# FFN input product of a hybrid decoder layer: the weights become the stationary operand, the tokens move

## The chip, the cores and the metric

The kernel runs on one core of one Trainium2 chip. The time is the device time of one execution in microseconds (us), the median of the runs. PE is TensorE (PEld its weight loads), ACT ScalarE, DVE VectorE, POOL GpSimd, SP the queue that issues the DMAs.

## The reference, cut to what matters

256 tokens of width 2048 pass one layer: gated token mixers, a cross-attention on memory tokens, and a convolution-gated FFN, each between RMS norms. Everything is float32. The change is in the FFN's input:

```
h = rmsnorm(x, g_ffn_pre)                  # (256, 2048)
a = h @ w_ffn_in                           # (256, 2 * 5632)
ap = pad(a, two rows of zeros in front)    # along the tokens
c = conv_b + sum over k of ap[k : k + 256] * conv_w[k],  k = 0, 1, 2
gate, up = c[:, :5632], c[:, 5632:]
y = (gelu(gate) * up) @ w_ffn_out
```

## The kernel before, in words

**Products.** Every large product is made of three: activations and weights are each split into a high part rounded to `F32R` and the float32 remainder (low part, also `F32R`), and hi·hi, hi·lo and lo·hi are summed in PSUM. Activations lie turned (channels on partitions, tokens along the row) in `actA`, `actB`, `gT`, `lat`, with index 0 for the high and 1 for the low part. 

**Units.** Weights are handled in units `v`, numbered through the kernel. A unit is 256 rows (two k-tiles of 128) by 512 columns. SP loads two units per DMA pair into `raw` (four slots, `load`, L303), after DVE has finished with the slot (`lo_done`). ACT rounds a unit into `whi` (`hi_at`, L925; four slots, so it waits for `w_used` of the unit four back), DVE subtracts to get `wlo` (`lo_at`, L1351), PE uses it (`unit`, L459, which calls `half`, L445, once for each half of 128 tokens). `half` loads the 128 tokens' block of `actA` as the stationary operand and streams 512 weight columns past it, three times for each k-tile (L454, L455, L456), into `acc[t]`. So a unit is 12 matmuls of 512 columns. After `unit` the result stands with tokens on partitions.

**FFN input.** `ffn_turn(i, first)` exists on PE (L845), ACT (L1279) and DVE (L1715), with the same steps k = 0 to 15 on each: k = 0 to 7 give 512 gate columns, k = 8 to 15 the 512 up columns that belong to them. Turn 0 is written out, turns 1 to 10 (`NF` = 11) are a loop. ACT takes each result from PSUM into `a_sb` at k = 7 and 15, and scales each token by its `rstd` there (`evac`, L939). The convolution runs along the tokens, so they must lie along the row: PE turns the block back with 8 transposes (`a_fill`, L833) at k = 9 for the gate and at k = 1 of the next turn for the up part (for the last turn in `fout`, L881). DVE's `conv` (L1679) reads the transposed block in PSUM: per 256 channels two `tensor_scalar` (L1684) and four `scalar_tensor_tensor` (L1687, L1691), at k = 9 and 11 for the gate, at k = 1 and 3 of the next turn for up (`up_conv`, L1695, which also multiplies by the gelu'd gate). ACT applies gelu at k = 13 and rounds the product into `gT` at k = 3 and 5 (`up_hi`, L1273); DVE makes its low part at k = 4 and 6 (`up_lo`, L1704). 

**What sets the order.** Each engine runs its own list, written out by hand; semaphores are the only link. On ACT and DVE the unit of weights for step k comes first, then that step's job. `fout` (24 steps for each of four blocks of 512 output columns) follows with the same scheme.

In the grouped pooling product, early in the kernel, there already are matmuls of the other kind (L595 to L597): a 128 x 128 block of weights is stationary and 256 tokens move.

```
pe.matmul(dst, wh, dh, start=(c == 0), stop=False)
pe.matmul(dst, wl, dh, start=False, stop=False)
mm = pe.matmul(dst, wh, dl, start=False, stop=(c == 1))
```

Of the kernel before, what the change touches and what calls it, by code (L numbers as in the profile page):

```python
# [22 lines left out]
ALU = mybir.AluOpType  # L23
# [6 lines left out]
P = 128  # L30
# [13 lines left out]
def hybrid_layer(nc, a, out, x3_spill):  # L44
# [41 lines left out]
    U_MQ = U_MKV + 2 * ND  # L86
    U_MO = U_MQ + ND
    U_FIN = U_MO + ND
    U_FOUT = U_FIN + 2 * NF


    T_X, T_Q, T_C, T_D, T_Y, T_O = 0, 8, 10, 12, 16, 20
# [32 lines left out]
    def sb(scope, name, shape, dt=F32):  # L125
        return scope.enter_context(nc.sbuf_tensor(name, shape, dt))

    def sem(name):
        return ctx.enter_context(nc.semaphore(name))
# [69 lines left out]
    mixmem.close()  # L199
    ffn = ExitStack()  # L200
    gT = sb(ffn, "gT", [P, 2, KF, S], F32R)
    a_sb = sb(ffn, "a_sb", [P, 2, TT, NC])
    cg = sb(ffn, "cg", [P, 4, S])
    cu = sb(ffn, "cu", [P, 4, S])
    ffn.close()
# [5 lines left out]
    ccol = cols[:, 0:8 * KF].rearrange("p (c f) -> p c f", c=4)  # L211
    gcol = cols[:, 8 * KF:8 * KF + NG]
    gpost = memv[:, 0, :]
    gpost3 = a_sb[:, :, :, :].rearrange("p a t n -> p (a t n)")
    mq_sb = bufY[:, :, 0:NC]
    mv_sb = bufY[:, :, NC:2 * NC]
    mp_sb = bufY[:, :, 2 * NC:2 * NC + S]
# [1 line left out]
    mqT = kch[:, :, :].rearrange("p t n -> p (t n)").rearrange("p (d s) -> p d s", s=S)  # L219


    bank = [ctx.enter_context(nc.psum_tensor(f"bank{i}", [P, 512], F32)) for i in range(8)]
    acc = bank[0:2]
    tr = bank[2:4]
    sc = bank[4:6]
    at = bank[6:8]
    four = bank[2:4] + bank[6:8]


    w_loaded = [sem(f"w_loaded{s}") for s in range(RAW_SLOTS)]  # L230
# [20 lines left out]
        "mv_ok", "m_filled", "m_max", "m_nmax", "m_exp", "m_rsum", "m_norm"))  # L251
    mpT_filled, mpT_out = sem("mpT_filled"), sem("mpT_out")
    spill, x3_in, stored = sem("spill"), sem("x3_in"), sem("stored")
    ga_filled, ua_filled, conv_step, gconv, uconv, gelu_ok, f_mul, f_hi, f_lo = (sem(n) for n in (
        "ga_filled", "ua_filled", "conv_step", "gconv", "uconv", "gelu_ok", "f_mul", "f_hi", "f_lo"))

    X3_ORDER = ((0, 0), (1, 0), (0, 1), (1, 1), (2, 0), (2, 1), (3, 0), (3, 1))

# [5 lines left out]
    def normed(n, t=TT - 1):  # L264

        return n + 1 + (t if n in (N_Y2, N_Y3) else 0) + (1 if n > N_Y2 else 0)
# [177 lines left out]
    def _(pe):  # L444
# [385 lines left out]
                x3_fill(k - 5)  # L830


        def a_fill(m, i, banks, done):  # L833
            for t in range(TT):
                pe.wait_ge(acc_out[t], U_FIN + 2 * i + m + 1)
            if m == 1 or not isinstance(i, int) or i > 0:
                pe.wait_ge(gconv, 2 * i + 2 * m)
            for b in range(2):
                for j in range(2):
                    for t in range(TT):  # L840
                        mm = pe.transpose(banks[b][:, j * S + t * P:j * S + (t + 1) * P],  # L841
                                          a_sb[:, m, t, (2 * b + j) * P:(2 * b + j + 1) * P], ident[:, :])
                mm.then_inc(done, 1)

        def ffn_turn(i, first):  # L845
            for k in range(4 if first else 0, 16):
                if first and k in (4, 6):
                    pe.wait_ge(t_out, T_X3 + k + 2)
                unit(V_FIN + 16 * i + k, k, lhsA, (2 * (k % 8), 2 * (k % 8) + 1), NC, U_FIN + 2 * i + k // 8,
                     k % 8 == 0, k % 8 == 7)  # L850
                if first and k == 4:
                    x3_fill(6)
                    x3_fill(7)
                if k == 1 and not first:
                    a_fill(1, i - 1, at, ua_filled)
                if k == 9:
                    a_fill(0, i, sc, ga_filled)

        for t in range(TT):
            for k in range(4):  # L860
# [20 lines left out]
        def fout(n, first, units=24):  # L881
            k0 = 0
            for k in range(units):
                kc = (2, 1, 2, 2, 2, 2)[k % 6]
                if first and k0 <= 4 * (NF - 1) < k0 + kc:
                    pe.wait_ge(f_lo, 2 * NF)
                unit(V_FOUT + 24 * n + k, k, lhsG, range(k0, k0 + kc), NC, U_FOUT + n, k == 0, k == 23)
                k0 += kc
                if first and k == 1:
                    a_fill(1, NF - 1, at, ua_filled)  # L890

        pe.wait_ge(f_lo, 2 * NF - 2)
        fout(0, True)
        with pe.Fori(1, ND - 1) as n:
            fout(n, False)
# [12 lines left out]
    def _(act):  # L908
# [370 lines left out]
        def ffn_turn(i, first):  # L1279
            for k in range(16):  # L1280
                if first and k == 4:
                    x3_split(6)
                    x3_split(7)
                if k % 8 == 7:
                    m = k // 8
                    evac(U_FIN + 2 * i + m, V_FIN + 16 * i + k, [a_sb[:, m, t, :] for t in range(TT)], N_X3)
                if first and k == 6:
                    root(N_X3)
                hi_at(V_FIN, i, 16, k)
                if first and k == 6:  # L1290
                    act.wait_ge(res_done, 16)
                    act.dma_start(x3_spill.rearrange("(t p) d -> p t d", p=P), bufX[:, :, :]).then_inc(spill, 16)
                if first and k in (2, 3):
                    x3_square(k + 2)
                if first and k == 4:
                    x3_square(6)
                    x3_square(7)
                if not first and k in (3, 5):
                    up_hi(i - 1, k // 4)
                if k == 13:  # L1300
                    act.wait_ge(gconv, 2 * i + 2)
                    g = cg[:, :, :].rearrange("p f s -> p (f s)")
                    act.activation(g, g, ACT.Gelu_apprx_tanh).then_inc(gelu_ok, 1)
# [6 lines left out]
        def fout(n, first):  # L1310
            for k in range(24):
                if k == 23:
                    branch_out(U_FOUT, n, V_FOUT + 24 * n + 23, chunk(y3, n), N_Y3)
                hi_at(V_FOUT, n, 24, k)
                if first and k == 0:
                    act.wait_ge(w_used, V_FOUT)
                    act.dma_start(x3[:, :, :], x3_spill.rearrange("(t p) d -> p t d", p=P)).then_inc(x3_in, 16)
                if first and k in (3, 5):
                    up_hi(NF - 1, k // 4)
                if first and k == 6:  # L1320
                    act.wait_ge(ua_filled, 2 * NF)
                    act.dma_start(gpost3, a["g_ffn_post"].broadcast_to([P, D])).then_inc(gpost_in, 16)

        fout(0, True)
# [14 lines left out]
    def _(dve):  # L1339
# [338 lines left out]

        def conv(src, dst, col, first_step, done):  # L1679

            tile = [(src[:, j * S:(j + 1) * S], dst[:, j, :],
                     [ccol[:, c, bass.ds(col + j, 1)] for c in range(4)]) for j in range(2)]
            for x, y, w in tile:
                dve.tensor_scalar(y, x, w[2], w[3], ALU.mult, ALU.add).then_inc(conv_step, 1)  # L1684
            for j, (x, y, w) in enumerate(tile):
                dve.wait_ge(conv_step, first_step + j + 1)
                dve.scalar_tensor_tensor(out=y[:, 1:S], in0=x[:, 0:S - 1], scalar=w[1], in1=y[:, 1:S],  # L1687
                                         op0=ALU.mult, op1=ALU.add).then_inc(conv_step, 1)
            for j, (x, y, w) in enumerate(tile):
                dve.wait_ge(conv_step, first_step + j + 3)  # L1690
                last = dve.scalar_tensor_tensor(out=y[:, 2:S], in0=x[:, 0:S - 2], scalar=w[0], in1=y[:, 2:S],  # L1691
                                                op0=ALU.mult, op1=ALU.add)
            last.then_inc(done, 1)

        def up_conv(i, b):  # L1695

            u = cu[:, 2 * b:2 * b + 2, :]
            dve.wait_ge(ua_filled, 2 * i + b + 1)
            dve.wait_ge(gelu_ok, i + 1)
            conv(at[b], u, 4 * i + KF + 2 * b, 16 * i + 8 + 4 * b, uconv)  # L1700
            dve.wait_ge(uconv, 2 * i + b + 1)
            dve.tensor_tensor(u, u, cg[:, 2 * b:2 * b + 2, :], ALU.mult).then_inc(f_mul, 1)

# [3 lines left out]
            dve.tensor_tensor(g[1], cu[:, 2 * b:2 * b + 2, :], f32(g[0]), ALU.subtract).then_inc(f_lo, 1)  # L1707

        def up_job(i, k):
            if k in (1, 3):  # L1710
                up_conv(i, k // 2)
            if k in (4, 6):
                up_lo(i, k // 2 - 2)

        def ffn_turn(i, first):  # L1715
            for k in range(16):
                if first and k == 1:
                    x3_residual(3, 0)
                    x3_residual(3, 1)
                if first and k == 4:  # L1720
                    x3_split(6)
                    x3_split(7)
                if first and k == 6:
                    norm(N_X3, 8)
                lo_at(V_FIN, i, 16, k)
                if not first:
                    up_job(i - 1, k)
                if k in (9, 11):
                    b = k // 2 - 4
                    dve.wait_ge(ga_filled, 2 * i + b + 1)  # L1730
                    conv(sc[b], cg[:, 2 * b:2 * b + 2, :], 4 * i + 2 * b, 16 * i + 4 * b, gconv)

        ffn_turn(0, True)
        with dve.Fori(1, NF) as i:
            ffn_turn(i, False)

# [56 lines left out]
```

## Time and profile before

| | |
|---|---|
| median of 3 runs | 1823.71 us (1823.45 to 1824.02) |
| span of the profiled execution | 1822.3 us (its own time is not given apart from its span) |
| PE busy | 1810.9 us, 99% of the span |
| DVE, ACT busy | 1016.6 us (56%), 927.7 us (51%) |
| granted TensorE clock | mean 0.999 |
| DMA queues' share of 16 engines | 53.1% and 1.6% |

The span runs from the first to the last instruction. A matmul's duration in the rows reaches to its modelled end and overlaps the next one; what a matmul costs in a stream is the distance from its start to the next one's start. Weight loads (PEld) overlap matmuls. FFN input lasts from about 1054 to 1574 us, the FFN output product from there to the end.

### The profile page before, as it was taken

To read this page: it belongs to the slowest core of one execution; us is meant where nothing else is said; L and a number is where in the kernel's file an instruction comes from. 1 tells how busy PE (TensorE), PEld (TensorE's weight loads), DVE (VectorE), ACT (ScalarE), POOL (GpSimd) and SP (SyncE) were. 2 spreads that over 40 slices of the span, in tenths; PEclk is the share of its full clock that TensorE was granted. 3 is DMA by queue.
4 is the path that set the end of the run, shared out by engine and by line. 5 is a ranking of instruction groups with operands and counts; after the bars stand their busy time and mean duration, and the time that the engine had idled before them with its cause. 6 is when DMAs were issued, how large, how long until landed. Compare 5 with 4: busy or idle time off the path is not lost.

```text
span 1822.3 us, 24021 instructions
## 1 busy us (share of the span) xinstructions
PE 1810.9 (99%) x8228; PEld 1483.6 (81%) x8228; DVE 1016.6 (56%) x1416; ACT 927.7 (51%) x1269; POOL 60.5 (3%) x132
## 2 busy tenths in 40 slices
PE   9999999999999999999999999999999999999998
PEld 7888888888887888888888878888888888888886
DVE  5554555555555554544444476666666666744444
ACT  7555556565546554544444464444444444443443
POOL 4000000000000200000000100000000000000000
PEclk9999999999999999999999999999999999999999
DMA  8465544455556655555444555555555555655553
GB/s 283 150 187 183 167 155 155 156 160 173 200 192 213 203 186 182 179 181 191 142 138 163 191 207 184 180 183 184 182 177 176 180 183 178 240 196 189 190 189 110
DMA packets 166408, 330.69 MB, mean 181 GB/s; under 512 B 7846, under 2 KB 13398, under 8 KB 164950
## 3 DMA queue, kind: packets, MB, share of 16 engines
q1 hardware_dynamic: 164806, 318.48, 53.1%
q10 hardware_dynamic: 1552, 11.54, 1.6%
q8 instruction: 31, 0.51, 0.1%
q14 instruction: 19, 0.16, 0.0%
HBM read 325.81 MB, written 4.19 MB: 181 GB/s over the span
## 4 chain that ended last, share of the span: by engine, by line
PE 98%; DVE 1%; ACT 0%; DMA 0%; issue 0%; SPq 0%; DVEq 0%; ACTq 0%
PE bank L454 30%; PE bank L456 30%; PE bank L455 30%; PE bank L841 1%; PE bank L486 1%; PE bank L770 1%; PE bank L787 1%; PE bank L653 1%; PE bank L652 1%; DMA bufX<-in_x 0%; PE bank L669 0%; PE bank L660 0%; DVE actA L1648 0%; PE bank L561 0%; PE bank L546 0%
## 5 line engine op out<-in xcount | busy, mean ns | idle before, releaser
L1348 DVE TENSOR_TENSOR wlo<-raw,whi 128x1024 fp32r<-128x1024 f32 x612 | 747.4, 1223 | 753.1 <-ACT whi L937 572.6
L937 ACT ACTIVATE whi<-raw 128x1024 fp32r<-128x1024 f32 x448 | 471.2, 1052 | 601.5 <-PE bank L456 601.4
L454 PE MATMUL bank<-whi,actA 128*128 128x512 f32 x1344 | 541.6, 403 | 1.3 <-DVE wlo L1348 0.5
L456 PE MATMUL bank<-whi,actA 128*128 128x512 f32 x1344 | 530.5, 395 | 0.0
L455 PE MATMUL bank<-wlo,actA 128*128 128x512 f32 x1344 | 530.2, 395 | 0.0
L456 PEld LDWEIGHTS bank<-whi,actA 128*128 128x128 f32 x1344 | 253.0, 188 | 59.4
L454 PEld LDWEIGHTS bank<-whi,actA 128*128 128x128 f32 x1344 | 253.1, 188 | 59.0 <-DVE wlo L1348 1.7
L455 PEld LDWEIGHTS bank<-wlo,actA 128*128 128x128 f32 x1344 | 253.3, 188 | 55.6
L923 ACT ACTIVATE whi<-raw 128x1024 fp32r<-128x1024 f32 (+1 forms) x164 | 168.7, 1032 | 172.5 <-PE bank L456 169.2
L454 PE MATMUL bank<-whi,actB 128*128 128x512 f32 x576 | 229.4, 398 | 0.0
L456 PE MATMUL bank<-whi,actB 128*128 128x512 f32 x576 | 227.4, 395 | 0.0
L455 PE MATMUL bank<-wlo,actB 128*128 128x512 f32 x576 | 227.3, 395 | 0.0
L454 PE MATMUL bank<-whi,gT 128*128 128x512 f32 x352 | 139.0, 395 | 0.0
L456 PE MATMUL bank<-whi,gT 128*128 128x512 f32 x352 | 138.9, 395 | 0.0
L455 PE MATMUL bank<-wlo,gT 128*128 128x512 f32 x352 | 138.9, 394 | 0.0
L456 PEld LDWEIGHTS bank<-whi,actB 128*128 128x128 f32 x576 | 108.3, 188 | 25.6
L455 PEld LDWEIGHTS bank<-wlo,actB 128*128 128x128 f32 x576 | 108.4, 188 | 24.7
L454 PEld LDWEIGHTS bank<-whi,actB 128*128 128x128 f32 x576 | 108.4, 188 | 24.7 <-DVE actB L1363 0.2
L455 PEld LDWEIGHTS bank<-wlo,gT 128*128 128x128 f32 x352 | 66.3, 188 | 15.6
L456 PEld LDWEIGHTS bank<-whi,gT 128*128 128x128 f32 x352 | 66.3, 188 | 15.5
L454 PEld LDWEIGHTS bank<-whi,gT 128*128 128x128 f32 x352 | 66.3, 188 | 15.4
L454 PE MATMUL bank<-whi,lat 128*128 128x512 f32 (+1 forms) x128 | 47.6, 372 | 0.4 <-ACT q_sb L949 0.4
(215 smaller groups left out, 1212.4 us busy)
## 6 DMA issues: line engine op xcount, KB each, us to landing
raw<-in_w_ffn_in SPq DMA_DIRECT2D x88, 1024.0 KB
raw<-in_w_in SPq DMA_DIRECT2D x48, 1024.0 KB
raw<-in_w_mem_kv SPq DMA_DIRECT2D x32, 1024.0 KB
raw<-in_w_ffn_out SPq DMA_DIRECT2D x32, 1024.0 KB
raw<-in_w_attn_br SPq DMA_DIRECT2D x16, 1024.0 KB
raw<-in_w_mix_out SPq DMA_DIRECT2D x16, 1024.0 KB
raw<-in_w_mem_q SPq DMA_DIRECT2D x16, 1024.0 KB
raw<-in_w_mem_o SPq DMA_DIRECT2D x16, 1024.0 KB
```

The lines of the kernel that those rows point to most:

```text
L454: pe.matmul(acc[t][:, 0:n], hi, wh, start=f, stop=False)
L455: pe.matmul(acc[t][:, 0:n], hi, wl, start=False, stop=False)
L456: mm = pe.matmul(acc[t][:, 0:n], lo, wh, start=False, stop=l)
L486: mm = pe.transpose(banks[fs % len(banks)][:, o:o + P], src[:, t, (k + j) * P:(k + j + 1) * P], ident[:, :])
L652: pe.matmul(dst, qkT[:, h, t * P:(t + 1) * P], qkT[:, h, S:S + w], start=True, stop=False)
L653: mm = pe.matmul(dst, qpeT[:, t * P:(t + 1) * P], kpeT[:, h, 0:w], start=False, stop=True)
L770: mm = pe.matmul(sc[0][:, t * S:(t + 1) * S], mqT[:, d, t * P:(t + 1) * P], memk[:, 4 * n + d, :], start=(d == 0), stop=(d == 3))
L787: mm = pe.matmul(tr[(k - 5) % 2][:, j * S:(j + 1) * S], mv_sb[:, b, d * P:(d + 1) * P], mpT[:, b, :], start=(b == 0), stop=(b == 1))
L841: mm = pe.transpose(banks[b][:, j * S + t * P:j * S + (t + 1) * P], a_sb[:, m, t, (2 * b + j) * P:(2 * b + j + 1) * P], ident[:, :])
L923: act.activation(whi[:, vs % AHEAD, 0:w], raw[:, c, vs % 2, 0:w], ACT.Copy).then_inc(hi_done, 1)
L937: act.activation(whi[:, ks % AHEAD, 0:w], raw[:, c, ks % 2, 0:w], ACT.Copy).then_inc(hi_done, 1)
L1348: dve.tensor_tensor(wlo[:, vs % AHEAD, 0:w], raw[:, c, vs % 2, 0:w], f32(whi[:, vs % AHEAD, 0:w]), ALU.subtract).then_inc(lo_done, 1)
```

## The change

For all of FFN input but the first eight units, PE runs `turned` in place of `unit`: a 128 x 128 block of `whi` is stationary while 512 columns move (the high and the low part of the 256 tokens side by side), then the block of `wlo` at the same place while the 256 high-part columns move. The result has channels on partitions and tokens along the row. Four PSUM banks hold the four blocks of 128 channels; columns 0 to 255 of a bank hold (whi + wlo)·hi, columns 256 to 511 whi·lo. Gate uses banks 0, 1, 4, 5, up uses 2, 3, 6, 7. ACT copies the first half of each bank to `asum` in two instructions, DVE adds the second half and multiplies by `rtok`, which holds each token's `rstd` along the row on every partition (`halves`), and `conv` reads `asum`. `rtok` is made once, in turn 0, by a matmul of ones with two diagonal blocks (`r_diag`, `r_fill`). The first eight units keep the old form, with one `a_fill`. The job steps on DVE and ACT shift as shown. PE waits for `gconv` ahead of step 0 and for `uconv` ahead of step 8.

```diff
-    U_FOUT = U_FIN + 2 * NF
+    U_FOUT = U_FIN + 1
-    a_sb = sb(ffn, "a_sb", [P, 2, TT, NC])
+    asum = sb(ffn, "asum", [P, 2, 4, S])
+    rtok = sb(ffn, "rtok", [P, S])
+    psum = ctx.enter_context(nc.psum_tensor("bank", [P, 8, 512], F32))
+    bank = [psum[:, i, :] for i in range(8)]
+    FIRST = ((0, 4), (2, 6))
...
-        def a_fill(m, i, banks, done):
+        def a_fill():
...
+        def r_fill():
+            pe.wait_ge(rdiag_ok, 2)
+            for t in range(TT):
+                mm = pe.matmul(acc[0][:, t * P:(t + 1) * P], ones, rdiag[:, t, :], start=True, stop=True)
+            mm.then_inc(r_filled, 1)
+
+        def turned(v, vs, m, k):
+            pe.wait_ge(lo_done, v + 1)
+            s = vs % AHEAD
+            for kk in range(2):
+                kt = 2 * k + kk
+                for j in range(4):
+                    dst = bank[FIRST[m][j // 2] + j % 2]
+                    o = kk * NC + j * P
+                    pe.matmul(dst[:, :], whi[:, s, o:o + P], actA[:, :, kt, :],
+                              start=(kt == 0), stop=False)
+                    mm = pe.matmul(dst[:, 0:S], wlo[:, s, o:o + P], actA[:, 0, kt, :],
+                                   start=False, stop=(kt == KD - 1))
+            mm.then_inc(w_used, 1)
 
         def ffn_turn(i, first):
             for k in range(4 if first else 0, 16):
...
-                unit(V_FIN + 16 * i + k, k, lhsA, (2 * (k % 8), 2 * (k % 8) + 1), NC, U_FIN + 2 * i + k // 8,
-                     k % 8 == 0, k % 8 == 7)
+                if first and k < 8:
+                    unit(V_FIN + k, k, lhsA, (2 * k, 2 * k + 1), NC, U_FIN, False, k == 7)
+                else:
+                    if not first and k == 0:
+                        pe.wait_ge(gconv, 2 * i)
+                    if not first and k == 8:
+                        pe.wait_ge(uconv, 2 * i)
+                    turned(V_FIN + 16 * i + k, k, k // 8, k % 8)
...
-                if k == 1 and not first:
-                    a_fill(1, i - 1, at, ua_filled)
-                if k == 9:
-                    a_fill(0, i, sc, ga_filled)
+                if first and k == 9:
+                    a_fill()
+                    r_fill()
...
-                if first and k == 1:
-                    a_fill(1, NF - 1, at, ua_filled)
+        pe.wait_ge(gconv, 2 * NF)
...
-                if k % 8 == 7:
+                if first and k == 7:
+                    evac(U_FIN, V_FIN + k, [a_sb[:, t, :] for t in range(TT)], N_X3)
+                elif k % 8 == 7:
                     m = k // 8
-                    evac(U_FIN + 2 * i + m, V_FIN + 16 * i + k, [a_sb[:, m, t, :] for t in range(TT)], N_X3)
+                    act.wait_ge(w_used, V_FIN + 16 * i + k + 1)
+                    if not first:
+                        act.wait_ge((gconv, uconv)[m], 2 * i)
+                    for b in range(2):
+                        act.activation(asum[:, m, 2 * b:2 * b + 2, :],
+                                       psum[:, FIRST[m][b]:FIRST[m][b] + 2, 0:S], ACT.Copy).then_inc(half_out, 1)
...
-                if not first and k in (3, 5):
+                if not first and k in (3, 6):
                     up_hi(i - 1, k // 4)
...
-                if first and k == 6:
-                    act.wait_ge(ua_filled, 2 * NF)
+                if first and k == 8:
+                    act.wait_ge(uconv, 2 * NF)
                     act.dma_start(gpost3, a["g_ffn_post"].broadcast_to([P, D])).then_inc(gpost_in, 16)
...
+        def halves(i, m, b):
+            n = 4 * i + 2 * m - 2 + b
+            a = asum[:, m, 2 * b:2 * b + 2, :]
+            dve.wait_ge(half_out, n + 1)
+            dve.tensor_tensor(a, psum[:, FIRST[m][b]:FIRST[m][b] + 2, S:2 * S], a, ALU.add).then_inc(sum_step, 1)
+            dve.wait_ge(sum_step, 2 * n + 1)
+            dve.tensor_tensor(a, a, rtok[:, :].unsqueeze(1).broadcast_to([P, 2, S]), ALU.mult).then_inc(sum_step, 1)
...
         def up_job(i, k):
-            if k in (1, 3):
-                up_conv(i, k // 2)
-            if k in (4, 6):
+            if k in (0, 3):
+                halves(i, 1, k // 3)
+            if k in (1, 4):
+                up_conv(i, k // 3)
+            if k in (5, 7):
                 up_lo(i, k // 2 - 2)
+
+        def gate_job(i, k):
+            if k in (8, 10):
+                halves(i, 0, k // 2 - 4)
+            if k in (9, 11):
+                b = k // 2 - 4
+                conv(summed(i, 0, b), cg[:, 2 * b:2 * b + 2, :], 4 * i + 2 * b, 16 * i + 4 * b, gconv)
+
+        def r_diag():
+            dve.wait_ge(rstd_done, normed(N_X3))
+            dve.memset(ones, 1.0).then_inc(rdiag_ok, 1)
+            for t in range(TT):
+                last = dve.tensor_scalar(rdiag[:, t, :], ident[:, :], rstd[:, N_X3, t:t + 1], None, ALU.mult)
+            last.then_inc(rdiag_ok, 1)
```

## Rows read from the trace of the kernel before

**Rows 1.** The page: span, busy time, granted clock and DMA in 40 slices.

```profile
span 1822.3 us, 24021 instructions
PE 1810.9 (99%) x8228; PEld 1483.6 (81%) x8228; DVE 1016.6 (56%) x1416; ACT 927.7 (51%) x1269; POOL 60.5 (3%) x132
...
PEclk9999999999999999999999999999999999999999
DMA  8465544455556655555444555555555555655553
```

**Rows 2.** The chain that ended last, by line; then pieces: start us, us, what.

```profile
by line: PE bank L454 30.2%; PE bank L456 30.1%; PE bank L455 30.1%; PE bank L841 1.1%; PE bank L486 0.8%; PE bank L770 0.8%; PE bank L787 0.8%; PE bank L653 0.6%; PE bank L652 0.6%; DMA bufX<-in_x 0.4%; PE bank L669 0.4%; PE bank L660 0.4%
...
1110.89 0.87 PE bank L841 x8
1134.08 0.87 PE bank L841 x8
1157.27 0.87 PE bank L841 x8
...
1551.44 0.87 PE bank L841 x8
1573.22 0.87 PE bank L841 x8
```

**Rows 3.** Groups of PE by form: count | busy us, mean ns | idle before.

```profile
L454 PE MATMUL bank<-whi,actA 128*128 128x512 f32 x1344 | 541.6, 403 | 1.3 <-DVE wlo L1348 0.5 <-DVE actA L1648 0.4 <-ACT bufY L1113 0.3
L456 PE MATMUL bank<-whi,actA 128*128 128x512 f32 x1344 | 530.5, 395 | 0.0
L455 PE MATMUL bank<-wlo,actA 128*128 128x512 f32 x1344 | 530.2, 395 | 0.0
...
L841 PE MATMUL bank<-ident,a_sb 128*128 128x128 f32 x176 | 22.8, 272 | 0.0
```

**Rows 4.** Waits in the FFN loop, engines then DMA queue: us, times, longest.

```profile
ACT whi L937 <- PE bank L456: 226.7, 139, 2.6
DVE wlo L1348 <- ACT whi L937: 145.2, 109, 2.1
...
SPq L310 <- DVE wlo L1348: 409.6, 80, 5.8
```

**Rows 5.** One loop turn: us, busy by engine (PE, PEld, DVE, ACT, POOL), clock, DMA, GB/s.

```profile
1157.27:1203.64 46.37, 46.37 (x210) 37.83 (x209) 31.66 (x44) 21.50 (x23) 0.00 (x0) 1.00 0.56 181
```

**Rows 6.** Timeline of PE around one `a_fill`: start us, us, instruction.

```profile
1133.44 0.39 PE L455 MATMUL bank<-wlo,actA 128*128 128x512 f32 x1
1133.68 0.40 PE L456 MATMUL bank<-whi,actA 128*128 128x512 f32 x1
1133.92 1.03 PE L841 MATMUL bank<-ident,a_sb 128*128 128x128 f32 x8
1134.71 0.47 PE L454 MATMUL bank<-whi,actA 128*128 128x512 f32 x1
1135.02 0.39 PE L455 MATMUL bank<-wlo,actA 128*128 128x512 f32 x1
```

**Rows 7.** Timeline of PE, the 256-column matmuls of the grouped pooling product.

```profile
117.01 0.28 PE L595 MATMUL bank<-actB,whi 128*128 128x256 f32 x1
117.13 0.28 PE L596 MATMUL bank<-actB,wlo 128*128 128x256 f32 x1
...
119.86 0.28 PE L595 MATMUL bank<-actB,whi 128*128 128x256 f32 x1
119.97 0.28 PE L596 MATMUL bank<-actB,wlo 128*128 128x256 f32 x1
120.10 0.28 PE L597 MATMUL bank<-actB,whi 128*128 128x256 f32 x1
120.22 0.39 PE L454 MATMUL bank<-whi,actB 128*128 128x512 f32 x1
```

**Rows 8.** Timeline of PEld (weight loads) in the same stretch.

```profile
117.13 0.19 PEld L597 LDWEIGHTS bank<-actB,whi 128*128 128x128 f32 x1
117.25 0.19 PEld L595 LDWEIGHTS bank<-actB,whi 128*128 128x128 f32 x1
...
120.45 0.19 PEld L456 LDWEIGHTS bank<-whi,actB 128*128 128x128 f32 x1
120.68 0.19 PEld L454 LDWEIGHTS bank<-whi,actB 128*128 128x128 f32 x1
```

**Rows 9.** Instruction groups of DVE over the whole run.

```profile
L1684 DVE TENSOR_SCALAR cu<-bank,cols 128x256 f32<-128x256 f32 x44 | 21.8, 537 | 0.0
...
L1702 DVE TENSOR_TENSOR cu<-cu,cg 128x512 f32<-128x512 f32 x22 | 15.2, 692 | 0.8
...
L1511 DVE TENSOR_SCALAR prob<-prob,rsum 128x256 f32<-128x256 f32 x16 | 5.6, 348 | 0.0
...
L1395 DVE TENSOR_TENSOR y<-bank,a_sb 128x512 f32<-128x512 f32 x2 | 1.4, 681 | 0.0
```

**Rows 10.** Timeline of DVE, first part of one turn [idle before <-releaser].

```profile
1112.02 1.23 DVE L1348 TENSOR_TENSOR wlo<-raw,whi 128x1024 fp32r<-128x1024 f32 x1 [1.57 <-ACT whi L937]
1113.16 0.99 DVE L1684 TENSOR_SCALAR cu<-bank,cols 128x256 f32<-128x256 f32 x2
...
1115.75 0.69 DVE L1702 TENSOR_TENSOR cu<-cu,cg 128x512 f32<-128x512 f32 x1
1116.36 1.22 DVE L1348 TENSOR_TENSOR wlo<-raw,whi 128x1024 fp32r<-128x1024 f32 x1
1118.47 1.23 DVE L1348 TENSOR_TENSOR wlo<-raw,whi 128x1024 fp32r<-128x1024 f32 x1 [0.90 <-ACT whi L937]
```

**Rows 11.** Timeline of ACT over the end of the gate columns.

```profile
1127.14 0.69 ACT L949 ACTIVATE a_sb<-bank,rstd 128x512 f32<-128x512 f32 x1 [0.34 <-PE bank L456]
1128.53 0.69 ACT L949 ACTIVATE a_sb<-bank,rstd 128x512 f32<-128x512 f32 x1 [0.71 <-PE bank L456]
1129.12 1.05 ACT L937 ACTIVATE whi<-raw 128x1024 fp32r<-128x1024 f32 x1
```

More of the change, by code:

```diff
@@ L213, in hybrid_layer @@
     gpost = memv[:, 0, :]
-    gpost3 = a_sb[:, :, :, :].rearrange("p a t n -> p (a t n)")
+    gpost3 = asum[:, :, :, :].rearrange("p m j s -> p (m j s)")
+    a_sb = asum[:, 0, :, :].rearrange("p j s -> p (j s)").rearrange("p (t n) -> p t n", t=TT)
+    ones = cu[:, 0, 0:P]
+    rdiag = cu[:, 1, :].rearrange("p (t s) -> p t s", t=TT)
     mq_sb = bufY[:, :, 0:NC]
@@ L219, in hybrid_layer @@
     mqT = kch[:, :, :].rearrange("p t n -> p (t n)").rearrange("p (d s) -> p d s", s=S)
-    bank = [ctx.enter_context(nc.psum_tensor(f"bank{i}", [P, 512], F32)) for i in range(8)]
+    psum = ctx.enter_context(nc.psum_tensor("bank", [P, 8, 512], F32))
+    bank = [psum[:, i, :] for i in range(8)]
     acc = bank[0:2]
@@ L253, in hybrid_layer @@
     spill, x3_in, stored = sem("spill"), sem("x3_in"), sem("stored")
-    ga_filled, ua_filled, conv_step, gconv, uconv, gelu_ok, f_mul, f_hi, f_lo = (sem(n) for n in (
-        "ga_filled", "ua_filled", "conv_step", "gconv", "uconv", "gelu_ok", "f_mul", "f_hi", "f_lo"))
+    ga_filled, conv_step, gconv, uconv, gelu_ok, f_mul, f_hi, f_lo = (sem(n) for n in (
+        "ga_filled", "conv_step", "gconv", "uconv", "gelu_ok", "f_mul", "f_hi", "f_lo"))
+    half_out, sum_step, rdiag_ok, r_filled, r_out = (sem(n) for n in (
+        "half_out", "sum_step", "rdiag_ok", "r_filled", "r_out"))
     X3_ORDER = ((0, 0), (1, 0), (0, 1), (1, 1), (2, 0), (2, 1), (3, 0), (3, 1))
@@ L830, in _ @@
                 x3_fill(k - 5)
-        def a_fill(m, i, banks, done):
+        def a_fill():
             for t in range(TT):
-                pe.wait_ge(acc_out[t], U_FIN + 2 * i + m + 1)
-            if m == 1 or not isinstance(i, int) or i > 0:
-                pe.wait_ge(gconv, 2 * i + 2 * m)
+                pe.wait_ge(acc_out[t], U_FIN + 1)
             for b in range(2):
@@ L840, in a_fill @@
                     for t in range(TT):
-                        mm = pe.transpose(banks[b][:, j * S + t * P:j * S + (t + 1) * P],
-                                          a_sb[:, m, t, (2 * b + j) * P:(2 * b + j + 1) * P], ident[:, :])
-                mm.then_inc(done, 1)
+                        mm = pe.transpose(sc[b][:, j * S + t * P:j * S + (t + 1) * P],
+                                          a_sb[:, t, (2 * b + j) * P:(2 * b + j + 1) * P], ident[:, :])
+                mm.then_inc(ga_filled, 1)
+        def r_fill():
[16 more added lines that the diff above has]
+            mm.then_inc(w_used, 1)
         def ffn_turn(i, first):
@@ L873, in _ @@
         ffn_turn(0, True)
+        pe.wait_ge(r_out, 1)
         with pe.Fori(1, NF) as i:
@@ L1289, in ffn_turn @@
                 hi_at(V_FIN, i, 16, k)
+                if first and k == 9:
+                    act.wait_ge(r_filled, 1)
+                    act.activation(rtok[:, :], acc[0][:, 0:S], ACT.Copy).then_inc(r_out, 1)
                 if first and k == 6:
@@ L1317, in fout @@
                     act.dma_start(x3[:, :, :], x3_spill.rearrange("(t p) d -> p t d", p=P)).then_inc(x3_in, 16)
-                if first and k in (3, 5):
+                if first and k in (3, 6):
                     up_hi(NF - 1, k // 4)
-                if first and k == 6:
-                    act.wait_ge(ua_filled, 2 * NF)
+                if first and k == 8:
+                    act.wait_ge(uconv, 2 * NF)
                     act.dma_start(gpost3, a["g_ffn_post"].broadcast_to([P, D])).then_inc(gpost_in, 16)
@@ L1679, in conv @@
         def conv(src, dst, col, first_step, done):
[L1681 removed]
+            tile = [(src[j], dst[:, j, :],
                      [ccol[:, c, bass.ds(col + j, 1)] for c in range(4)]) for j in range(2)]
@@ L1693, in conv, with summed @@
             last.then_inc(done, 1)
+        def halves(i, m, b):
[5 more added lines that the diff above has]
+            dve.tensor_tensor(a, a, rtok[:, :].unsqueeze(1).broadcast_to([P, 2, S]), ALU.mult).then_inc(sum_step, 1)
+        def summed(i, m, b):
+            dve.wait_ge(sum_step, 2 * (4 * i + 2 * m - 2 + b) + 2)
+            return [asum[:, m, 2 * b + j, :] for j in range(2)]
         def up_conv(i, b):
             u = cu[:, 2 * b:2 * b + 2, :]
-            dve.wait_ge(ua_filled, 2 * i + b + 1)
             dve.wait_ge(gelu_ok, i + 1)
-            conv(at[b], u, 4 * i + KF + 2 * b, 16 * i + 8 + 4 * b, uconv)
+            conv(summed(i, 1, b), u, 4 * i + KF + 2 * b, 16 * i + 8 + 4 * b, uconv)
             dve.wait_ge(uconv, 2 * i + b + 1)
@@ L1725, in ffn_turn @@
                 lo_at(V_FIN, i, 16, k)
+                if first and k == 7:
+                    r_diag()
+                if first and k in (9, 11):
+                    b = k // 2 - 4
+                    dve.wait_ge(ga_filled, b + 1)
+                    conv([sc[b][:, j * S:(j + 1) * S] for j in range(2)], cg[:, 2 * b:2 * b + 2, :], 2 * b, 4 * b,
+                         gconv)
                 if not first:
                     up_job(i - 1, k)
[L1728 to L1731, printed above, removed]
+                    gate_job(i, k)
         ffn_turn(0, True)
+        dve.wait_ge(r_out, 1)
         with dve.Fori(1, NF) as i:
```

## The prediction

> **What bounds the kernel now.** I read the page first: PE is busy for 1810.9 of 1822.3 us and its granted clock is full in every slice [rows 1], so whatever goes from PE's stream comes off the time, as long as nothing new makes PE wait. The chain of waits says the same from the end: 90% of it is the three matmul lines of the 512-column products, 1.1% the transposes of `a_fill` [rows 2]. The groups by form show that PE waits for next to nothing even there: 1.3 us ahead of 1344 matmuls [rows 3]. In the loop ACT waits for PE, DVE waits for ACT, and the DMA queue for DVE [rows 4]; no wait of ACT for a transfer is among them. So PE sets the pace, and the others follow with slack. One turn takes 46.37 us, in which DVE is busy for 31.66 and ACT for 21.50 [rows 5].
>
> A matmul's duration there (395 ns) is of no use for the sum, since matmuls overlap; the distance between starts is. From the turn: 46.37 us, less two `a_fill` at 0.876 us (next part), over 192 matmuls gives 232.4 ns for 512 columns, or 2.79 us for a unit.
>
> **What goes.** `a_fill` stands 22 times in the trace (176 transposes at 8 each [rows 3]), and every one lies on the chain [rows 2]. One stays. What one costs: the last 512-column matmul ahead of it starts at 1133.68, the first transpose at 1133.92, the next product at 1134.71 and the one behind that only at 1135.02 [rows 6]. From 1133.68 to 1135.02 are 1.34 us, where two distances of 0.232 would stand without the transposes: 0.876 us each (the chain shows 0.87). 21 x 0.876 = **18.4 us off**.
>
> **What changes in PE's products.** The kernel has 176 units of FFN input, 168 of which take the new form. Columns are the same: before 12 x 512 = 6144, after 8 x 512 + 8 x 256 = 6144. Instructions are not: 16 matmuls and 16 weight loads in place of 12 and 12. The nearest rows for 256 columns behind a fresh 128 x 128 block of weights are those of the grouped pooling product: 26 distances from 117.01 to 120.10 us, 118.8 ns each, with a weight load started once per matmul at the same pace [rows 7, 8]. A pair of the new form is then 232.4 + 118.8 = 351.2 ns, against 1.5 x 232.4 = 348.6 before: 2.6 ns more, times 1344 pairs = **3.5 us on**.
>
> What the trace does not show is a moving operand in two pieces (high and low part lie 16 KB apart) and the two shapes in turn. Bounds: below, the part of the cost that does not grow with columns could vanish: from 118.8 and 232.4 the growth is 113.6 ns per 256 columns, so 340.8 ns a pair, 7.8 under before, 10.5 us off where I count 3.5 on. Above, a 256-column matmul could last as long as its weight load (188 ns, [rows 8] shows it as 0.19): 93 us more. I take 351.2, by the row that has the same operands and widths, and that was measured while loads overlapped loads.
>
> The two matmuls of `r_fill` cost some 0.11 us each (eight transposes of the same 128 columns take 0.87): **0.2 us on**, once. `r_diag` is four short DVE instructions ahead of that, in turn 0; PE asks for them two units later, which covers them; uncovered they would be about 1 us, once.
>
> **DVE.** Per turn it gets four `halves`, each a sum of PSUM and SBUF over 512 (681 ns in the nearest row) and a product over 512 in SBUF (692) [rows 9]: 5.5 us. `conv`'s eight `tensor_scalar` now read SBUF; they took 537 ns from PSUM, and the same kind from SBUF takes 348 [rows 9]: 1.5 us less. So 31.66 becomes 35.7 us (37.2 if that gain fails) in a turn of some 44.9. That costs nothing as long as each deadline holds. The tightest is new: PE waits for `uconv` before step 8, while behind this wait stand all its products. Started back to back from step 0's weights, DVE does five units of `wlo` (about 1.13 us apart [rows 10]), two `halves` (1.3), one `up_conv` (3.2 from the first `tensor_scalar` to the next `wlo`: 1113.16 to 1116.36 [rows 10]) and a `conv` of 2.6: 14.1 us, or 15.1 with the wait for step 4's weights. These start about 1.1 us after unit 0 (ACT's rounding [rows 11]), and unit 7 ends 7 x 2.79 = 19.5 us after unit 0. **Slack 3.3 us: nothing on the path.** The `wlo` of four units ahead have three units, 8.4 us, less 1.1 and 1.2 and the backlog of at most 3.9 (one job): over 2 us. The first block of `fout` has some half units, and there about 1.5 us are left by the same count. If this cover were gone, PE would wait for `wlo` by what DVE is late.
>
> **ACT** evacuates twice 512 elements as before (690 ns each); but before, the first copy ran during the second half of unit 7, and now both wait for its end, so the rounding of the next weights comes some 0.7 us later [rows 11] than now, and DVE's `halves` behind it. `up_hi` moves from step 5 to 6, `up_lo` by one step; `gT` is not wanted before `fout`. All cost 0. The wait for `gconv` ahead of gelu holds ACT's next weights by 0.2 us at most, inside its slack of 1.2 to 1.7 us per step. PE's wait for `gconv` before step 0: the gate's second `conv` ends about one and a half units before. **DMA:** SP issues loads as `lo_done` allows; these come up to 2.5 us later, and SP now waits up to 5.8 us per chunk while ACT never waits for data [rows 4], so 0. The gain vector's load in `fout` goes from step 6 to 8; it is wanted some 40 us later: 0. The waits of `unit` for `acc_out` at the column's borders go, worth 0 (they are in the 1.3 us).
>
> **Sum.** −18.4 + 3.5 + 0.2 = −14.7 us: the span 1822.3 becomes 1807.6. The runs' median stands 1.4 us above this span (the page gives no other time of that execution); with it, 1823.7 becomes **1809.0 us**, 0.8% less. About 0.2%, 3.6 us, is what a measurement of this kernel can tell from no change.
>
> **Rivals.**
> *A. The weight load shows behind the short matmul (slower).* Place: each `wlo` matmul of 256 columns, during which the next `whi` block must come in. Price: 188 − 119 = 69 ns x 1344 = 93 us: about 1902. For it: the load's 188 ns are longer than the matmul's 119. Against: [rows 7, 8] are that very case, and loads run at 0.12 distance, overlapping one another. It decides from 11 ns a pair (no gain) and 13.6 ns (slower by 0.2%); 6% in all, half of it for such a partial price from the split operand, at about 1830.
> *A2.* If no load ran beside a matmul at all, each unit would pay four loads more: 4 x 168 x 188 ns = 126 us, 1935 in all. Rows speak plainly against it: 512 columns and a load of 188 ns fit into 232 ns [rows 6, 8]. 1%. The Trainium skill, "TensorE: Matmul & The Clock Gate", in its part on row and column tiling, says that a weight load overlaps matmuls in flight only where the row groups differ, which they don't here; and it prices 128 columns at 107 ns, which as an estimate is 72 us for those loads. By that rule the time would be near 1880; the trace disagrees, with distances of 232.4 ns.
> *B. DVE gates PE at step 8.* Price: lateness beyond 3.3 us, in each of ten turns. If `halves` cost double (2.6 us each), 0.7 us are still left; it takes 5.1 us of lateness a turn to lose the 14.7 and 3.6 more. For: DVE goes from 68% to 80% of the turn and jobs stand behind the weights in one list. Against: the count above. 4%, at about 1815 to 1822, mostly still faster.
> *C. The pair is cheaper* (a fixed part of some ns is saved where the same bank follows at once): down to −28.7 us, 1795. 5%.
> *D. It doesn't do what it says:* the transposes stay or the old units stay in the loop. The diff leaves neither. Under 1%, 1824.
>
> **How the numbers follow.** Forecast 83%, A and A2 7%, B 4%, C 5%, D 1%. The range: below, the pair's surcharge gone and a quarter of C's gain on top (−3.5, −3): 1802.5. Above, 5 ns on each 512-column matmul, as much as a matmul's whole fixed part (6.7 us), and 0.3 us of waiting in each of ten turns (3 us): 1819. Left out: A, A2, most of C, half of B and some of the forecast's tail, 18%. Faster by over 0.2%: forecast, C and three quarters of B, less a tail of 2%: 0.88. Slower: A, A2: 0.07. Within: 0.05.
>
> **What would show it.** Right: a turn of 44.9 us (before 46.37); `a_fill`'s line with 8 transposes; distances of 232 and 119 ns in turn; DVE near 35.7 us busy in a turn; no wait of PE for `uconv`, `gconv` or `wlo` in the loop; the part of the time outside FFN input unchanged. Wrong: distances of 188 for the short ones (A), a recurring gap before step 8 (B), 512-column starts further apart than 232 (the split operand), or a granted clock below full.

## The result and the profile after

| | us | ratio to before, 95% interval |
|---|---|---|
| before | 1823.70 (1823.45 to 1824.02) | |
| changed | 1808.99 (1808.44 to 1809.08) | 0.9917 (0.9903 to 0.9932) |

14.7 us faster, 0.8%. The page of the changed kernel, whose profiled execution took 1808.4 us, answers to [rows 1]:

```profile
span 1806.7 us, 25113 instructions
PE 1795.1 (99%) x8736; PEld 1501.0 (83%) x8736; DVE 1058.4 (59%) x1503; ACT 922.0 (51%) x1270; POOL 60.7 (3%) x132
...
DVE  5554555555555554544444477777777777844444
...
PEclk9999999999999999999999999999999999999999
```

DVE's row of the kernel before was:

```profile
DVE  5554555555555554544444476666666666744444
```

PE is the bound as before, at full clock; DVE is busier in the FFN slices (mostly 7 tenths where it was 6), and the rows of PE and of the clock are the same. The groups of PE by form answer to [rows 3]:

```profile
L868 PE MATMUL bank<-actA,whi 128*128 128x512 f32 x1344 | 472.0, 394 | 0.0
L870 PE MATMUL bank<-actA,wlo 128*128 128x256 f32 x1344 | 380.2, 283 | 0.0
...
L848 PE MATMUL bank<-ident,asum 128*128 128x128 f32 x8 | 1.0, 272 | 0.0
...
L856 PE MATMUL bank<-cu 128*128 128x128 f32 x4 | 0.6, 275 | 0.0
```

1344 pairs of the new form, no idle time in front of either half. One `a_fill` (8 transposes, L848) is left of 22. The timeline of PE in turn 0 shows it, the two matmuls of `r_fill` behind it (L856), and then the pairs; it answers to [rows 6, 7]:

```profile
1086.59 1.04 PE L848 MATMUL bank<-ident,asum 128*128 128x128 f32 x8
1087.46 0.61 PE L856 MATMUL bank<-cu 128*128 128x128 f32 x4
1087.82 0.48 PE L868 MATMUL bank<-actA,whi 128*128 128x512 f32 x1
1088.14 0.28 PE L870 MATMUL bank<-actA,wlo 128*128 128x256 f32 x1
1088.26 0.40 PE L868 MATMUL bank<-actA,whi 128*128 128x512 f32 x1
...
1089.66 0.40 PE L868 MATMUL bank<-actA,whi 128*128 128x512 f32 x1
```

From the long matmul at 1088.26 to the one at 1089.66 are four pairs in 1.40 us. Over all pairs the starts are 230.6 ns (long to short) and 120.5 ns (short to long) apart: 351.1 ns a pair. Two turns of the loop, with the columns of [rows 5]:

```profile
1100.00:1144.93 44.93, 44.93 (x258) 39.38 (x257) 35.67 (x52) 22.26 (x25) 0.00 (x0) 1.00 0.57 186
1144.93:1189.87 44.94, 44.94 (x258) 39.41 (x257) 35.67 (x52) 20.91 (x24) 0.00 (x0) 1.00 0.56 186
```

A turn takes 44.94 us where it took 46.37, so ten turns give 14.3 of the 14.7 us. The rest is the `a_fill` that went from `fout` (0.9) against turn 0's dearer pairs and `r_fill` (0.6 together). By the starts on PE, FFN input lasts 500.2 us where it lasted 513.9, and from `fout`'s first product to the end are 252.5 us where there were 253.4 (the last `a_fill` lay there): 14.6 us in all. The spans differ by 15.6 us. The other 0.9 us lies ahead of FFN input, in products that the change does not touch; it builds up in steps of some 0.06 us between 290 and 862 us, and its cause is open. DVE is busy for 35.67 us of a turn (31.66 before). The waits in the loop answer to [rows 4]:

```profile
ACT whi L971 <- PE bank L870: 208.8, 139, 1.8
DVE wlo L1392 <- ACT whi L971: 90.7, 90, 2.6
```

DVE waits 91 us for ACT where it waited 145. Part of its added work fills that idle time, and PE waits for nothing in this stretch.

### The profile page after: what moved, and what is told of

Its sections match the earlier page's. It is cut to its first block, busy times and chain, and to the rows that moved or that the text cites. A ratio compares the mean times of both kernels' runs of the same rounds, so it can differ in the third digit from the quotient of the medians.

```text
span 1806.7 us, 25113 instructions
## 1 busy us (share of the span) xinstructions
PE 1795.1 (99%) x8736; PEld 1501.0 (83%) x8736; DVE 1058.4 (59%) x1503; ACT 922.0 (51%) x1270; POOL 60.7 (3%) x132
## 4 chain that ended last, share of the span: by engine, by line
PE 98%; DVE 1%; ACT 0%; DMA 0%; issue 0%; SPq 0%; DVEq 0%; ACTq 0%
PE bank L462 22%; PE bank L464 22%; PE bank L463 22%; PE bank L868 17%; PE bank L870 9%; PE bank L494 1%; PE bank L778 1%; PE bank L795 1%; PE bank L660 1%; PE bank L661 1%; DMA bufX<-in_x 0%; PE bank L677 0%; PE bank L668 0%; DVE actA L1692 0%; PE bank L569 0%
## 5 line engine op out<-in xcount | busy, mean ns | idle before, releaser
L868 PE MATMUL bank<-actA,whi 128*128 128x512 f32 x1344 | 472.0, 394 | 0.0
L870 PE MATMUL bank<-actA,wlo 128*128 128x256 f32 x1344 | 380.2, 283 | 0.0
L868 PEld LDWEIGHTS bank<-actA,whi 128*128 128x128 f32 x1344 | 252.5, 188 | 58.1
L462 PE MATMUL bank<-whi,actA 128*128 128x512 f32 x672 | 274.7, 409 | 1.3 <-DVE wlo L1392 0.5
L464 PE MATMUL bank<-whi,actA 128*128 128x512 f32 x672 | 265.3, 395 | 0.0
L463 PE MATMUL bank<-wlo,actA 128*128 128x512 f32 x672 | 265.0, 394 | 0.0
L870 PEld LDWEIGHTS bank<-actA,wlo 128*128 128x128 f32 x1344 | 252.8, 188 | 0.0
L462 PEld LDWEIGHTS bank<-whi,actA 128*128 128x128 f32 x672 | 126.6, 188 | 30.1 <-DVE wlo L1392 1.7
L464 PEld LDWEIGHTS bank<-whi,actA 128*128 128x128 f32 x672 | 126.4, 188 | 29.7
L463 PEld LDWEIGHTS bank<-wlo,actA 128*128 128x128 f32 x672 | 126.8, 189 | 26.8
```

The source lines that it names most:

```text
L462: pe.matmul(acc[t][:, 0:n], hi, wh, start=f, stop=False)
L463: pe.matmul(acc[t][:, 0:n], hi, wl, start=False, stop=False)
L464: mm = pe.matmul(acc[t][:, 0:n], lo, wh, start=False, stop=l)
L868: pe.matmul(dst[:, :], whi[:, s, o:o + P], actA[:, :, kt, :], start=(kt == 0), stop=False)
L870: mm = pe.matmul(dst[:, 0:S], wlo[:, s, o:o + P], actA[:, 0, kt, :], start=False, stop=(kt == KD - 1))
```

## The experiments

Times are medians. Each is compared with runs of the kernel before on the same chip (1823.2 to 1823.8); ratios are to those, with their 95% interval. "Changed" is 1809.0.

**1. The transposes put back.**

```diff
+                    if k % 8 == 0:
+                        for j in range(8):
+                            pe.transpose(bank[FIRST[k // 8][j // 4]][:, j % 4 * P:(j % 4 + 1) * P], ident[:, :],
+                                         ident[:, :])
                     turned(V_FIN + 16 * i + k, k, k // 8, k % 8)
```

> The changed kernel with eight transposes of the identity put in front of the first matmul of each of the 21 columns in the new form (their results are overwritten). Theory (PE is the bound and the transposes it lost are the gain): 21 x 0.876 us = 18.4 us more than the changed kernel's 1809.0, so 1827.4, and 3.7 us above the kernel before, which is the dearer pairs and r_fill. Rival (the gain came from waits at the columns' borders that the new form no longer has, and transposes at a border are partly hidden): clearly less, 1809 to 1820.

Measured: 1827.2 us (1.0018, 1.0009 to 1.0028), 18.2 above the changed kernel and 3.4 above the kernel before. First the pieces of its chain, then the group:

```profile
1526.49 0.87 PE bank L887 x8
1549.83 0.87 PE bank L887 x8
```

```profile
L887 PE MATMUL bank<-ident 128*128 128x128 f32 x168 | 21.7, 272 | 0.0
```

168 transposes at 0.87 us for eight, 23.34 us from one lot to the next, where a column without them takes 22.47 (half of 44.94). Nothing of them hides at the border of a column. This kernel has every cost of the new form and all 22 lots of transposes, so it also measures the form's price: 3.4 us over the kernel before, where 3.7 were counted.

**2. Three quarters of the transposes taken from the kernel before.**

```diff
-                for j in range(2):
-                    for t in range(TT):
+                for j in range(1, 2):
+                    for t in range(1, TT):
                         mm = pe.transpose(banks[b][:, j * S + t * P:j * S + (t + 1) * P],
```

> The kernel before with two of the eight transposes in each of the 22 a_fill, so that three quarters of the convolution's input is stale. Theory: six transposes at 0.109 us less, 22 times, 14.4 us: 1823.7 - 14.4 = 1809.3. If the switch between the float32 transposes and the F32R products costs something of its own, it stays in this kernel: 8 transposes were 0.876, or 0.109 each with nothing over, so the theory expects no rest. Rival (transposes partly hidden by waits that then show): 1812 or more.

Measured: 1809.6 us (0.9919, 0.9903 to 0.9936), 14.2 less. A turn of 45.07 us, with the columns of [rows 5]:

```profile
1110.00:1155.07 45.07, 45.07 (x198) 36.52 (x197) 31.70 (x45) 21.49 (x23) 0.00 (x0) 1.00 0.54 187
```

The turn is 1.30 us shorter (46.37 before) for 12 transposes less, 0.108 each. So the same time per transpose comes off in the old form as goes on in the new one.

**3. The long matmul split in two of 256 columns.**

```diff
-                    pe.matmul(dst[:, :], whi[:, s, o:o + P], actA[:, :, kt, :],
-                              start=(kt == 0), stop=False)
+                    pe.matmul(dst[:, 0:S], whi[:, s, o:o + P], actA[:, 0, kt, :],
+                              start=(kt == 0), stop=False)
+                    pe.matmul(dst[:, S:2 * S], whi[:, s, o:o + P], actA[:, 1, kt, :],
+                              start=False, stop=False)
```

> The changed kernel with each 512-column matmul of the new form split in two of 256 with the same block of weights: the same columns, 24 matmuls and 24 weight loads in a unit for 16. Theory (a matmul costs its columns and a fixed part of about 5 ns, and a load hides behind 256 columns): three times 118.8 ns for 351.2, 5.2 ns x 1344 = 7.0 us more, 1816. Rival A (a load of 188 ns shows in part behind 256 columns when loads follow without a long matmul in between): over 1830, up to 1344 x (3 x 188 - 351) = 286 us more.

Measured: 1816.2 us (0.9957, 0.9940 to 0.9974), 7.2 above the changed kernel. The timeline of PE:

```profile
1199.94 0.28 PE L872 MATMUL bank<-actA,wlo 128*128 128x256 f32 x1
1200.06 0.28 PE L868 MATMUL bank<-actA,whi 128*128 128x256 f32 x1
1200.17 0.28 PE L870 MATMUL bank<-actA,whi 128*128 128x256 f32 x1
1200.29 0.28 PE L872 MATMUL bank<-actA,wlo 128*128 128x256 f32 x1
```

Every matmul has a load in front of it and they start 0.12 us apart (118.7 ns in the mean over all). Rival A is out, even with no long matmul to run ahead in. Three such distances are 4.9 ns longer than the pair's 351.1, so one more matmul for the same columns costs some 5 ns. Over 1344 pairs that is 6.6 us, which is what FFN input is longer in the two traces; the other 0.6 us of the 7.2 lies outside of it.

**4. The short matmul split in two of 128 columns.**

```diff
-                    mm = pe.matmul(dst[:, 0:S], wlo[:, s, o:o + P], actA[:, 0, kt, :],
-                                   start=False, stop=(kt == KD - 1))
+                    for t in range(TT):
+                        mm = pe.matmul(dst[:, t * P:(t + 1) * P], wlo[:, s, o:o + P],
+                                       actA[:, 0, kt, t * P:(t + 1) * P], start=False,
+                                       stop=(kt == KD - 1 and t == TT - 1))
```

> The changed kernel with each 256-column matmul of the new form split in two of 128: the same columns, 24 loads in a unit for 16, and now 128 columns to hide one. Theory if a load never limits: distances 231 + 2 x 62 = 355 ns against 351, some 5 us more, 1814. I expect it to limit here, though: no row of before has a load starting less than 109 ns behind the one ahead of it. If 109 ns is the pace of loads, a triple lasts three loads at least and the two short ones 109 each: 231 + 218 = 449 ns at most, 98 ns x 1344 = 131 us more, about 1940; less if the loads run ahead during the long matmul. The Trainium skill, TensorE: Matmul & The Clock Gate, LDWEIGHTS, prices a load of 128 columns at 107 ns, by which the estimate would be the same.

Measured: 1947.1 us (1.0676, 1.0658 to 1.0694), 138 above the changed kernel, for the same columns and the same number of instructions as in 3. PE, then the weight loads, over one triple:

```profile
1200.36 0.45 PE L868 MATMUL bank<-actA,whi 128*128 128x512 f32 x1
1200.64 0.33 PE L871 MATMUL bank<-actA,wlo 128*128 128x128 f32 x2
1200.81 0.45 PE L868 MATMUL bank<-actA,whi 128*128 128x512 f32 x1
```

```profile
1200.30 0.19 PEld L868 LDWEIGHTS bank<-actA,whi 128*128 128x128 f32 x1
1200.41 0.42 PEld L871 LDWEIGHTS bank<-actA,wlo 128*128 128x128 f32 x2
1200.75 0.19 PEld L868 LDWEIGHTS bank<-actA,whi 128*128 128x128 f32 x1
```

From one long matmul to the next are 0.45 us (453.3 ns in the mean; 284, 58 and 111 ns between the starts of the three). The loads start at 1200.30, 1200.41 and, as the pair of them lasts 0.42 us, 1200.64; the next is at 1200.75. No load here starts less than 0.11 us (108 to 111 ns) behind the load ahead of it. The load for the second short matmul comes only at 1200.64, when the first one starts, so in these rows a load is at most one matmul ahead. 128 columns are over before the next load is in: the triple's 453 ns add up as 231 ns for the long matmul and 111 for each short one.

So a load does show behind a short enough matmul, as in rival A, but the price is set by the 110 ns from load to load and not by the 188 ns of a load's row, by which rival A was priced. Where it sets in, between 256 and 128 columns, was not measured. If it is where a matmul takes less than a load's 110 ns, the change's 120.5 ns stand 10 ns above it; that is an estimate. The Trainium skill ("TensorE: Matmul & The Clock Gate", LDWEIGHTS) gives 107 ns for a load of 128 columns, by which the estimate is some 126 us; the runs show loads 108 to 111 ns apart, which agrees.

**5. DVE's added work left out.**

```diff
             dve.wait_ge(half_out, n + 1)
-            dve.tensor_tensor(a, psum[:, FIRST[m][b]:FIRST[m][b] + 2, S:2 * S], a, ALU.add).then_inc(sum_step, 1)
-            dve.wait_ge(sum_step, 2 * n + 1)
-            dve.tensor_tensor(a, a, rtok[:, :].unsqueeze(1).broadcast_to([P, 2, S]), ALU.mult).then_inc(sum_step, 1)
```

(and the wait for `sum_step` in `summed`)

> The changed kernel without the two DVE instructions of halves (the low part's product with the weights and the tokens' scale are left out of the result): 42 times 1.4 us of DVE work less, some 58 us busy. Theory (DVE is hidden behind PE): no difference from the changed kernel, 1809.0, within 0.5 us. Rival B (DVE's list holds PE at step 8 or through wlo): below 1807.

Measured: 1808.7 us (0.9919, 0.9902 to 0.9936). No difference that these runs can tell: the 58 us (the durations of the two lines left out) are wholly beside PE's work.

**6. More work for DVE, to find its slack.** N = 2, 3, 4 products more behind each `halves` of the up part:

```diff
+            if m == 1:
+                for e in range(N):
...
+                    dve.tensor_tensor(cu[:, 2 * b:2 * b + 2, :], a, a, ALU.mult).then_inc(more, 1)
```

> The changed kernel with two further DVE products over 512 elements, 0.72 us apart, behind each halves of the up part (steps 0 and 3). In the changed kernel's trace uconv is done 3.2 us ahead of PE's step 8, and DVE has 0.8 us of idle time in between the two. Added 2.9 us a turn, less 0.8: 2.1 us later, under 3.2, so nothing in the loop. In the first block of fout the tightest wlo has 2.5 us; 2.9 added: up to 0.4 us, once. Theory: 1809.0 to 1809.5. Rival B (DVE already gates): 10 turns x up to 2.9 us, 1820 to 1838.

> As before with three further products each: 4.3 us a turn, less 0.8 of idle time, less 3.1 to 3.2 of slack: 0.3 to 0.4 us in each of 10 turns, and 1.7 us once in fout. Theory with the slack as read from the trace: 1814 to 1815. If the slack were larger than the trace shows: 1811 at most.

> As before with four each: 5.8 us a turn, less 0.8 and 3.1 to 3.2: 1.8 us in each of 10 turns and about 3.1 us once in fout, 21 us more: 1830. PE's trace should show the gap before step 8, ended by DVE's last conv line.

| N | us | above changed | ratio |
|---|---|---|---|
| 2 | 1808.7 | −0.3 | 0.9917 (0.9900 to 0.9933) |
| 3 | 1812.8 | 3.8 | 0.9938 (0.9922 to 0.9955) |
| 4 | 1828.8 | 19.8 | 1.0030 (1.0019 to 1.0042) |

The slack is read from DVE's timeline in the changed kernel, steps 0 to 4 of a turn:

```profile
1154.95 0.69 DVE L1744 TENSOR_TENSOR asum<-bank,asum 128x512 f32<-128x512 f32 x1
1155.67 0.69 DVE L1746 TENSOR_TENSOR asum<-asum,rtok 128x512 f32<-128x512 f32 x1
1156.62 1.23 DVE L1392 TENSOR_TENSOR wlo<-raw,whi 128x1024 fp32r<-128x1024 f32 x1 [0.26 <-ACT whi L971]
...
1162.23 1.23 DVE L1392 TENSOR_TENSOR wlo<-raw,whi 128x1024 fp32r<-128x1024 f32 x1 [0.30 <-ACT whi L971]
...
1165.04 1.23 DVE L1392 TENSOR_TENSOR wlo<-raw,whi 128x1024 fp32r<-128x1024 f32 x1 [0.26 <-ACT whi L971]
...
1167.62 0.87 DVE L1735 SCALAR_TENSOR_TENSOR cu<-asum,cols,cu 128x254 f32<-128x254 f32 x2
```

Step 8 of that turn begins on PE with the third of these. The second is the last matmul of the gate column, behind which ACT's first copy starts at 1172.46:

```profile
1171.82 0.40 PE L868 MATMUL bank<-actA,whi 128*128 128x512 f32 x1
1172.06 0.28 PE L870 MATMUL bank<-actA,wlo 128*128 128x256 f32 x1
1172.18 0.39 PE L868 MATMUL bank<-actA,whi 128*128 128x512 f32 x1
```

The `conv` of the second `up_conv`, which PE waits for, ends at 1168.49 (1167.62 + 0.87), 3.7 us ahead. The expectations went by 3.2 us. The bracketed idle times sum to 0.8. With N = 2 a turn is still as long as its PE work:

```profile
1150.00:1194.94 44.94, 44.94 (x258) 39.39 (x257) 38.32 (x57) 21.15 (x23) 0.00 (x0) 1.00 0.54 187
```

With N = 3 the waits in the loop show a first sign, PEld's sequencer at the new line ten times, once a turn; with N = 4 (second fence) both that and the wait for DVE's last `conv` line:

```profile
PEld bank L869 <- issue: 2.9, 10, 0.3
```

```profile
PEld bank L869 <- issue: 17.5, 10, 1.8
...
PE bank L869 <- DVE cu L1736: 14.3, 10, 1.4
```

From the end of this `conv` to PE's step 8 are 3.68 us in the changed kernel, 1.44 with N = 2, and 0.13 with N = 3 and N = 4, where PE stands waiting. So the knee lies between N = 2 and 3. The traces account for both sides of it: a block of N products takes 0.72 us for each and 0.15 us until DVE goes on, 4.6 us a turn for N = 3 and 6.1 for N = 4; less 0.8 of idle time and 3.55 of slack (3.68 without the 0.13) leaves 0.24 and 1.7 us. Turns take 45.18 and 46.62 us, 0.24 and 1.68 more than 44.94. N = 3 came out 1 to 2 us cheaper than expected: in the loop the larger slack and the 0.15 us of each block, which was not counted, nearly cancel (0.24 us a turn for 0.3 to 0.4), and in `fout` PE waited 1.0 us where 1.7 were counted.

**7. The moving operand in one piece.**

```diff
-                    pe.matmul(dst[:, :], whi[:, s, o:o + P], actA[:, :, kt, :],
+                    pe.matmul(dst[:, :], whi[:, s, o:o + P], actA[:, 0, 2 * k:2 * k + 2, :],
```

> The changed kernel with the 512 moving columns of each pair taken as one piece (the high parts of two neighbouring k-tiles, which lie side by side) in place of two pieces 16 KB apart; the product with the low parts is left out of the result and another put in its place. Theory (a moving operand in two pieces costs nothing): 1809.0, distances of 231 and 120 ns as in the changed kernel. Rival (two pieces have a price, hidden in the 351 ns of the pair): up to 5 ns a pair less, 6.7 us, 1802.

Measured: 1808.6 us (0.9919, 0.9902 to 0.9935); distances of 230.6 and 120.5 ns in both kernels. Two pieces 16 KB apart cost nothing that these runs can tell.

**8. The jobs at their old steps.**

```diff
-            if k in (0, 3):
-                halves(i, 1, k // 3)
-            if k in (1, 4):
-                up_conv(i, k // 3)
-            if k in (5, 7):
+            if k in (0, 2):
+                halves(i, 1, k // 2)
+            if k in (1, 3):
+                up_conv(i, k // 2)
+            if k in (4, 6):
```

(and `up_hi` at 3 and 5)

> The changed kernel with DVE's and ACT's jobs of the up part at the steps that the kernel before had: up_conv at 1 and 3, up_lo at 4 and 6, up_hi at 3 and 5, halves at 0 and 2. Theory (all of it lies beside PE's work, with 2 to 3 us to spare): 1809.0, within 0.5 us. Rival (the shifted steps are what keeps wlo in time): PE waits for wlo in the loop, ten turns of up to 1 us, up to 1819.

Measured: 1808.7 us (0.9917, 0.9900 to 0.9933), and PE waits for nothing from 1090 to 1540 us. The shifted steps are worth nothing in time, either way.

## Why the prediction was right

- **Sum.** 1809.0 forecast, 1809.0 measured. The agreement to a tenth has luck in it: the runs of one kernel differ by 0.6 us and more, and the span was 1806.7 us where 1807.6 was forecast, 0.9 us less by the stretch ahead of FFN input. What the sum was about, FFN input and what follows, came out at 14.6 us for 14.7.
- **The transposes** (18.4 us off): experiment 1 gives 18.2, experiment 2 gives 14.2, where three quarters of them were to give 14.4. Since they stood on the chain with nothing beside them that PE waited for, the distance read around one `a_fill`, times their number, was the gain.
- **The pairs** (3.5 us on): 351.1 ns measured, 351.2 forecast, from rows of another product with the same widths. The split between the two was not as forecast (230.6 and 120.5 for 232.4 and 118.8); the sum is what counts.
- **`r_fill`** was mis-sized: 0.2 forecast, 0.45 measured (1087.46 to 1088.26 above are 0.80 us, of which a pair is 0.35). Its two float32 products stand in the trace as four matmuls, 0.11 us apart, while a transposition of as many columns stands as one at 0.11 us. Small here, and all but 0.1 us of it is made up by the pairs, which cost 2.5 ns more than before and not 2.6.
- **DVE**: 35.7 us a turn forecast, 35.67 measured, though `tensor_scalar` from SBUF took 408 ns, not 348 (8 x 0.06 = 0.5 us a turn on the sum of durations). The rows of neighbouring instructions overlap by up to 0.1 us, and more instructions overlap more; that took the 0.5 us off again, so this agreement is luck in part. The groups of DVE in the changed kernel:

```profile
L1746 DVE TENSOR_TENSOR asum<-asum,rtok 128x512 f32<-128x512 f32 x42 | 29.1, 692 | 1.5
L1744 DVE TENSOR_TENSOR asum<-bank,asum 128x512 f32<-128x512 f32 x42 | 28.7, 684 | 0.0
...
L1728 DVE TENSOR_SCALAR cu<-asum,cols 128x256 f32<-128x256 f32 x44 | 16.1, 408 | 0.0
```

- **The slack at step 8**: 3.3 us forecast from rows of before, 3.7 in the trace after, and experiment 6 found the knee there. Rival B falls as forecast: the up part's `halves` at double cost (2.9 us more) are experiment 6 with N = 2, and cost nothing.
- **Rival A** falls for this change (3) and is real in kind for a narrower one (4), at the price found there. Its 6% rested on the rows of the grouped product, which had the same widths and stood on the safe side. How near the edge lay (10 ns by the estimate above) was not in the prediction.
- **Rival A2**, and the rule of the Trainium skill ("TensorE: Matmul & The Clock Gate", on row and column tiling) that loads overlap only where row groups differ: the trace after disagrees again, with 351 ns for 768 columns and two loads. **C** was not seen: no fixed part was saved. Experiment 3 shows that a fixed part is there, 5 ns a matmul.
- **ACT, DMA and the moved steps** were counted at 0. No experiment varies ACT's copies or the transfers alone; the trace after shows that PE waits for none of them in the loop, and experiment 8 shows the same for the steps, within some tenths of a us.

## What to carry to other kernels

When PE is full, price an edit of its stream by distances between starts, not by durations, and take them from rows with the same shape and the same operand roles. Turning a product so that its result needs no transposition costs a few ns per extra matmul here and saves 0.109 us per float32 transposition, as long as every matmul still moves enough columns to cover the next weight load: 256 did, 128 did not. Not tried: the same turn for the memory keys and queries, which also are transposed behind their product (L734 and L763 of the kernel before); whether enough PSUM banks are free there is open. For the engines beside it, take the deadline that stands first in the list, subtract the work in front of it, and count idle time in between as slack too.

## What was not expected of the hardware

- Splitting each 256-column matmul in two of 128 cost 138 us, nine times what the whole change had gained, without one column more: between starts of loads lie at least 108 to 111 ns, though each load's row says 188 ns.
- In the same kernel the long matmul stretched as well: its row lasts 0.45 us (0.40 in the changed kernel), and the next start follows after 284 ns, not 231.
- A `tensor_scalar` over 256 float32 took 408 ns from SBUF with two per-partition scalars, and 539 from PSUM (turn 0 of the changed kernel); the one with a single scalar took 348 in [rows 9].
